# More expert slots in the last choosing phase of a decoder layer, and some summed by VectorE in the second score phase

## What was changed

The last choosing phase gets 112 slots, 240 to 351, in its ten beats; `mix_rest` has 160 left. VectorE sums half of slots 200 to 223 (pairs in turn), which TensorE summed before. In the choosing phases VectorE makes due sums at once and steps the sums with the products, so that the tile's end is added to `h1` right before the product of the next tile's first slot.

```diff
         last = first + SHARE["project"] + SHARE["delta_rule"] + SHARE["attention"] + SHARE["out_project"]
+        last += SHARE["score_and_choose"] * 3 // 5
         self.by_dve = [first <= i < last and (i - first) // PAIR % 2 == 1 for i in range(total)]
...
-    def dve(self, dve, n):
-        self.due.append(n)
+    def dve(self, dve, n, now=False):
+        self.due.append(0 if now else n)
         self.sum_rows(dve, self.due.pop(0))
+        if now:
+            self.sum_rest(dve)
         for i in self._next("dve", n):
             k, tt = i % RING, i // SLOTS
+            if now:
+                self.sum_rows(dve, 1)
             dve.wait_ge(self.full[k], 16 * (i // RING + 1))
...
-         "score_own": 14, "choose": 32}
+         "score_own": 14, "choose": 32, "choose_last": 112}
...
                     choice.halves(dve, g, part)
-                    mix.dve(dve, beats.get(5 * g + part, 0))
+                    mix.dve(dve, beats.get(5 * g + part, 0), True)
                 choice.pairs(dve, g)
-                mix.dve(dve, beats.get(5 * g + 2, 0))
+                mix.dve(dve, beats.get(5 * g + 2, 0), True)
                 choice.sub_keys(dve, 0)
-                mix.dve(dve, beats.get(5 * g + 3, 0))
+                mix.dve(dve, beats.get(5 * g + 3, 0), True)
                 choice.sub_keys(dve, 1)
                 choice.rows(dve, g)
-                mix.dve(dve, beats.get(5 * g + 4, 0))
+                mix.dve(dve, beats.get(5 * g + 4, 0), True)
...
-            mix = Mixing(nc, t, f, dram, cst, y, h1, idx, gates, acc, out, sum(SHARE.values()) + SHARE["choose"])
+            mix = Mixing(nc, t, f, dram, cst, y, h1, idx, gates, acc, out, sum(SHARE.values()))
...
-                    choose(nc, cst, scores, idx, gates, mix, 2 * part + 1, spread(list(range(10)), SHARE["choose"]))
+                    choose(nc, cst, scores, idx, gates, mix, 2 * part + 1, spread(list(range(10)), SHARE["choose_last" if part else "choose"]))
```

## What the kernel has to compute

```python
def peer(xn, w_pq, sub_keys, expert_u, expert_v):
    q = (xn @ w_pq).reshape(B, L, PEER_HEADS, 2, PEER_HALF)
    s = jnp.einsum('blhpc,hpkc->blhpk', q, sub_keys)
    sv, si = lax.top_k(s, PEER_TOPK)
    cand = (sv[..., 0, :, None] + sv[..., 1, None, :]).reshape(B, L, PEER_HEADS, PEER_TOPK * PEER_TOPK)
    cv, ci = lax.top_k(cand, PEER_TOPK)
    i1 = jnp.take_along_axis(si[..., 0, :], ci // PEER_TOPK, axis=-1)
    i2 = jnp.take_along_axis(si[..., 1, :], ci % PEER_TOPK, axis=-1)
    experts = i1 * N_KEYS + i2
    gates = jax.nn.softmax(cv, axis=-1)
    ...
    def block(args):
        xb, eb, gb = args
        h = jnp.einsum('ped,pd->pe', expert_u[eb], xb)
        return jnp.einsum('pe,ped->pd', jax.nn.gelu(h, approximate=False) * gb, expert_v[eb])
```

## Where the time went without the edit

| what | value |
|---|---|
| median of 3 runs | 2166.26 us (2165.37 to 2169.97) |
| the profiled execution | 2166.16 us |
| its span | 2164.3 us |
| TensorE busy | 1638.8 us (76%) |
| VectorE busy | 1310.0 us (61%) |
| ScalarE busy | 576.2 us (27%) |
| GpSimd busy | 659.1 us (30%) |
| moved by DMA | 596.22 MB, mean 275 GB/s |
| rate in the last loop | 420 GB/s in most slices |

### Profiler output for the unedited kernel

One profiled execution on the slowest core, in us unless ns is written; L12 is line 12 of the kernel. 1 busy time (PEld: TensorE's weight loads), 2 busy tenths in 40 slices (PEclk: granted clock), 3 DMA queues, 4 the chain that ended last, 5 costly groups with the idle time before them and its releaser, 6 DMA issues. The chain is left out here.

```text
span 2164.3 us, 20085 instructions
## 1 busy us (share of the span) xinstructions
PE 1638.8 (76%) x6211; PEld 1008.6 (47%) x6211; DVE 1310.0 (61%) x2892; ACT 576.2 (27%) x1532; POOL 659.1 (30%) x531
## 2 busy tenths in 40 slices
PE   7878857897567866868478879955577787787877
PEld 6668735675225643757245556522233333333323
DVE  4246643128995857988677455898455554555553
ACT  2212232112233624233357322321111111111111
POOL 0000000003242434334334332323445554455550
PEclk9959975798798987989768889977799999999998
DMA  4200000236787968667579789975799999999996
GB/s 164 74 1 1 1 30 0 91 134 276 304 342 323 375 262 344 229 268 292 206 275 331 303 358 359 339 309 225 316 420 420 421 420 420 421 420 421 420 420 283
DMA packets 88204, 596.22 MB, mean 275 GB/s; under 512 B 11268, under 2 KB 14468, under 8 KB 16952
## 3 DMA queue, kind: packets, MB, share of 16 engines
q0 software_dynamic: 73728, 536.90, 61.8%
q1 hardware_dynamic: 13240, 57.46, 7.3%
q10 hardware_dynamic: 1152, 0.81, 0.1%
HBM read 593.04 MB, written 2.10 MB: 275 GB/s over the span
## 5 line engine op out<-in xcount | busy, mean ns | idle before, releaser
L196 POOL DMA_INDIRECT ring<-in_expert_uv,idx x272 | 357.9, 1316 | 1162.7 <-DVE gates L1400 507.6
L1655 PE MATMUL acc<-big_ring,big_diag 128*128 128x512 f32 x960 | 472.8, 651 | 142.6 <-ACT big_diag L1642 142.6
L283 PE MATMUL acc<-ring,diag 128*128 128x512 f32 x784 | 395.8, 655 | 109.7 <-ACT diag L266 87.3
L1619 DVE CUSTOM_DVE_ANT_0 big_ring<-big_ring,y 128x1024 f32<-128x1024 f32 x240 | 293.9, 1226 | 279.1 <-DMA big_ring<-in_expert_uv,stage 279.1
L1655 PEld LDWEIGHTS acc<-big_ring,big_diag 128*128 128x128 f32 x960 | 194.2, 208 | 421.3 <-issue 230.2
L1600 POOL DMA_INDIRECT big_ring<-in_expert_uv,stage x240 | 295.4, 1231 | 279.8 <-PE acc L1655 237.7
L235 DVE CUSTOM_DVE_ANT_0 ring<-ring,y 128x1024 f32<-128x1024 f32 x272 | 322.4, 1222 | 55.3 <-DMA ring<-in_expert_uv,idx 53.7
L283 PEld LDWEIGHTS acc<-ring,diag 128*128 128x128 f32 x784 | 158.2, 211 | 305.3 <-issue 304.3
L1638 ACT ACTIVATE big_acts<-big_dots 128x4 f32<-128x4 f32 x60 | 12.3, 205 | 502.2 <-DVE big_dots L1619 502.2
L1454 PE MATMUL key_banks<-xnT,w_blocks 128*128 128x256 f32 x512 | 119.5, 388 | 1.6 <-DVE xnT L1498 1.6
L257 ACT ACTIVATE acts<-dots 128x2 f32<-128x2 f32 x136 | 27.4, 202 | 325.2 <-DVE dots L235 286.7
(11 more groups left out here) (284 smaller groups left out, 1972.3 us busy)
## 6 DMA issues: line engine op xcount, KB each, us to landing
w_blocks<-in_w_in SPq DMA_DIRECT2D x18, 1024.0 KB, 6.6
w_blocks<-in_w_pq SPq DMA_DIRECT2D x16, 1024.0 KB, 5.9
w_blocks<-in_w_out SPq DMA_DIRECT2D x8, 1024.0 KB, 7.1
ring<-in_expert_uv,idx POOLq DMA_INDIRECT x272, 8.7
big_ring<-in_expert_uv,stage POOLq DMA_INDIRECT x240, 27.4
h<-in_x SPq DMA_DIRECT2D x4, 512.0 KB, 5.9
keysT<-in_keysT SPq DMA_DIRECT2D x2, 1024.0 KB, 4.8
out<-h SPq DMA_DIRECT2D x4, 512.0 KB, 3.1
```

The source lines that it names most:

```text
L196: pool.indirect_dma_start(self.ring[:, k, :], None, self.uv, row).then_inc(self.full[k], 16)
L283: mm = pe.matmul(self.acc[:, a * 512:(a + 1) * 512], self.diag[:, m % DRING, :], self.ring[:, k, D + a * 512:D + (a + 1) * 512], start=ins ...
L1619: dve.tensor_tensor_reduce(out=ring[:, k, 0:D], in0=ring[:, k, 0:D], in1=xn[:, tt, :], scale=1.0, scalar=0.0, op0=ALU.mult, op1=ALU.add, a ...
L1655: mm = pe.matmul(acc[:, n * 512:(n + 1) * 512], diag[:, k, :], ring[:, k, D + n * 512:D + (n + 1) * 512], start=False, stop=False, skip_gr ...
```

## Expected

TensorE, then DMA at share 0.96, bounds the second score phase; gathers bound everything after. Last loop begins at 1722, plus 423 gives span 2145, less 5 for the score phase 2140, time 2 above: 2142 us, range 2122 to 2160.

## Measured

The kernel now needs 1.2% less time.

| | before | after |
|---|---|---|
| median | 2165.82 us (2163.17 to 2169.97, 4 runs) | 2139.6 us (2138.4 to 2143.03, 4 runs) |
| span of the profiled execution | 2164.3 us | 2136.6 us |
| VectorE busy | 1310.0 us | 1319.5 us |
| TensorE busy | 1638.8 us | 1611.5 us |
| mean DMA rate | 275 GB/s | 279 GB/s |

The ratio is 0.9877, with a 95% interval of 0.9862 to 0.9891: the kernel is 1.2% faster.

A forecast was written before the change was run, and what follows sets the result against it.

The forecast's parts named there:

- The main cause: Last choosing phase: VectorE's choosing and 112 products, 188 us, fit beneath the gathers' 280 us, so DMA sets the phase.
- The sizes of the two stages: Last choosing phase issues gathers from 1428, last loop begins at 1722 and takes 423 us, against 623 before.
- The way to a slower kernel: Last choosing phase: nine ring buffers too few, a gather every 2.86 us, phase ends at 1753, kernel about 2175; slower 0.08.
- The late tile sum: Last choosing phase, 1478 to 1519: loss lies where GpSimd waits 27.32 us, VectorE's tile sum coming two beats late.
- The second score phase: Second score phase: twelve slots, 21.6 us, leave TensorE, but DMA share 0.96 limits the gain to 4 us, perhaps 6.

## Looking back

### Why the prediction was right, and where its reasons were not

The forecast was 2142 us, faster by 1.1%; the kernel took 2139.6 us. Taken point by point:

**The main cause: choosing work that no gathers had run beside.** The prediction held that VectorE's choosing (about 59 us) and 112 products at 1.15 us, 188 us, would fit beneath the gathers of 112 slots at 2.5 us, 280 us, so that DMA would set the phase. This was so: VectorE was busy for 191.8 us of the phase's 291.1, and DMA moved 397 GB/s in it. Before, VectorE had been busy for 94.2 us of 114.4 while only 32 slots, 80 us of gathers, were there to run beside it. What the choosing phase and the last loop take together fell from 737.5 us to 713.2. Two parts of the change share this: the tile sum made early, with 32 slots kept, brought the two stages to 725.7 us, and 16 slots more to 713.1. With the added VectorE sums left out and the rest of the change in place the kernel took 2142.0 us beside 2166.7, ratio 0.9877, the ratio of the whole change.

In the Trainium skill, the page "Perfetto Trace Analysis" advises in its section "Optimization Strategy" to interleave regimes of a kernel where the most-contended engine differs. The traces here agree, and show the extent: with 48 slots in the phase it and the last loop took 713.1 us, with 80 slots 713.8, with 112 slots 713.9, all with the early tile sum, and 725.7 with 32. The gain is complete once the gathers beside the choosing last as long as VectorE's work there: 48 x 2.5 = 120 us, against 112.7 us of VectorE. The other 64 of the 80 slots moved brought nothing to the two stages together. The timed medians are 2147.1, 2148.2 and 2142.0 us for 48, 80 and 112 slots; the intervals of their ratios overlap, so whether 112 slots are faster by the last 5 us stays open.

**The sizes of the two stages.** The prediction had the last loop begin 295 us after the choosing phase and last 423 us: 291.1 and 422.1 us were measured. It took 97% of 420 GB/s, 407, for the gathers of the phase; the whole phase, with its end, had 397. The nine ring buffers were enough even for that: stretches of 40 us ran at 421 GB/s, and the one with the longest block of choosing (some ten us, from 1479) still at 401. The way to a slower kernel that it named, a gather every 2.86 us, was read from a stretch in which VectorE was busy for 39.3 of 40 us, and so told nothing of the ring:

```profile
1440.00:1480.00 40.00, 28.30 (x56) 11.55 (x56) 39.28 (x112) 12.46 (x38) 17.99 (x14) 0.87 0.96 395
```

The page "DMA: Bandwidth & Descriptors" of the Trainium skill says in its section "Where 436 GB/s comes from" that the HBM side binds transfers between HBM and SBUF, at about 358 GB/s for a core, which is half of a stack's 716 GB/s. This kernel runs on one core, and its traces don't show that bound, before or after: gathers from HBM ran at 420 to 421 GB/s. By that figure of the Trainium skill a slot of 1.05 MB would take 2.9 us as an estimate; the measured 2.5 us decides.

**The late tile sum.** The prediction put the loss in the last choosing phase in 1478 to 1519, where GpSimd waits 27.32 us because the tile sum comes two beats late; that gave this wait too much of the blame. With the early sum alone the kernel took 2157.8 us beside 2166.7 (ratio 0.996, 0.9947 to 0.9974), and the phase 104.4 us for 114.4. VectorE's busy time stayed at 94 us, and the 9.9 us in which it had waited on DMA vanished. A wait of 27 us on GpSimd was worth 10 us, since VectorE, which set the pace, worked through the rest. The early sum is also what makes room for large beats: with the sum two beats late, beats of 10 to 12 slots would need more ring buffers past a tile's end than the nine there are. That is argued from the code; 112 slots with the late sum were not tried.

**The second score phase.** Here the size was right and the reason wrong. The prediction held that TensorE gives up 21.6 us, but that DMA at a share of 0.96 leaves at most 5%, 4 to 6 us. The stage shortened by 5.7 us, and by 4.4 with the VectorE sums as the only change. But DMA was not the cap: when VectorE took 8 sums and not 12, in an otherwise unchanged kernel, the stage shortened by 9.2 us (one profile), and 407 GB/s flowed from 1320 to 1360 us where 363 had. The cap that the prediction missed was VectorE itself: from 1337.9 to 1374.9 us it had been busy for 36.2 of 37.0 us before the change (TensorE for 37.0), so there it had no time left for sums. It was idle for 42.3 us of the stage before, for 23.8 with 8 sums and for 23.5 with 12. So the last four sums gave nothing back and cost VectorE 5.0 us of work, and the stage with them is 4.8 us longer. GpSimd waited 32.8 us on VectorE's sums in the full change and 10.4 with 8 sums alone, but of the longer wait little reached VectorE: its waits for rows were 9.0 us with 12 sums as the only change, and 7.8 with 8. A DMA share of 0.96 at 363 GB/s was read as full, while the same trace has 0.98 at 407 in the last loop: a share near 1 did not mean that the rate was at its top.

That 4 to 6 us came out is therefore partly luck: the gain of the first eight sums was larger, and the last four took half of it back. In the timed runs the gain of the score phase hardly shows: with the twelve sums as the only change the kernel took 2164.6 us beside 2166.7 (ratio 0.9986, 0.9973 to 0.9999), and the change without them has the same ratio as the whole.

In the sum, -5.7 us for the score phase, -24.3 for the two stages behind it, and +2.3 from the stages ahead, where nothing was changed, give the -27.7 us of the profiled spans.

### What to carry to other kernels

When work of one engine and a stream of another are to be laid side by side, add up both: the gain grows until the stream is as long as the work beside it, and then stops (here by 48 slots of 112). A wait on an engine that feeds the limiting one is worth no more than the limiting engine's own idle time, so read that engine's waits first (9.9 us here, not 27.3). And work handed to another engine is free only while that engine has idle time in the same stretch: hand over what comes due there, and no more (eight sums here, not twelve). Eight sums in place of twelve in the full change, which the stage times would favour by some 3 to 5 us, were not run.

### What the runs showed of the hardware that had not been expected

- Nine buffers of 1 MB kept the 16 DMA engines at 421 GB/s over stretches of 40 us, the rate that the last loop reaches with sixteen. The median time from issue to landing was 13.9 us with nine, in the last choosing phase, and 27.5 us with sixteen, in the last loop: the further buffers only queue.
- The DMA share doesn't tell the rate: 0.93 stood beside 385 GB/s, 0.96 beside 363, 0.98 beside 407 and 1.01 beside 421.
- Stages of the same program before the change's place ended anywhere within 7 us (1273.9 to 1280.9), while the score phase behind them repeated within 0.2 us in five profiles. What moved in the former was not looked for.
